# Expert loop reordered: high products ahead of low ones, SiLU ahead of a cast, transposes ahead of the last up product

**Trace summary.** One profiled execution on the slowest core, in us unless ns is written; L12 is line 12 of the kernel. 1 busy time (PEld: TensorE's weight loads), 2 busy tenths in 40 slices (PEclk: granted clock), 3 DMA queues, 4 the chain that ended last, 5 costly groups with the idle time before them and its releaser, 6 DMA issues. The chain is left out here.

```text
span 3120.3 us, 39719 instructions
## 1 busy us (share of the span) xinstructions
PE 2535.2 (81%) x13702; PEld 2037.7 (65%) x13703; DVE 1786.3 (57%) x1935; ACT 1148.3 (37%) x1532; POOL 940.0 (30%) x736
## 2 busy tenths in 40 slices
PE   2599838889489889946899999998998959988872
PEld 1479725658378788835776676685685549887762
DVE  6488765536575666563337437437436553557676
ACT  0421133341354555543223223224123433555663
POOL 0132049964032222230025107107105101232333
PEclk8799969999699999975898998999998879999996
DMA  9411003351475676551222222313203143558776
GB/s 396 154 41 42 13 31 105 122 182 34 165 274 207 245 266 249 208 216 56 70 85 78 88 85 84 81 51 120 86 28 121 48 170 134 212 192 308 268 288 224
DMA packets 121385, 454.46 MB, mean 146 GB/s; under 512 B 11824, under 2 KB 45104, under 8 KB 93648
## 3 DMA queue, kind: packets, MB, share of 16 engines
q1 hardware_dynamic: 102416, 376.73, 33.8%
q0 software_dynamic: 18880, 76.55, 6.8%
HBM read 395.96 MB, written 65.67 MB: 148 GB/s over the span
## 5 line engine op out<-in xcount | busy, mean ns | idle before, releaser
L195 PE MATMUL ps<-w_low,x_high 128*128 128x256 f32 x1504 | 436.5, 290 | 19.4 <-DVE x_low L836 18.7
L196 PE MATMUL ps<-w_high,x_low 128*128 128x256 f32 x1504 | 426.4, 283 | 0.0
L197 PE MATMUL ps<-w_high,x_high 128*128 128x256 f32 x1504 | 426.2, 283 | 0.0
L826 DVE TENSOR_TENSOR w_low<-w_raw,w_high 128x2048 fp32r<-128x2048 f32 x160 | 408.3, 2578 | 26.5 <-ACT w_high L772 25.1
L772 ACT CAST w_high<-w_raw 128x2048 fp32r<-128x2048 f32 x184 | 347.9, 1907 | 126.3 <-DMA w_raw<-in_experts 125.3
L2088 POOL TENSOR_SCALAR work<-work,small 128x256 f32<-128x256 f32 x128 | 162.9, 1273 | 578.4 <-DMA work<-acs_rows 332.4
L195 PEld LDWEIGHTS ps<-w_low,x_high 128*128 128x128 f32 x1504 | 289.2, 192 | 37.6 <-issue 33.0
L196 PEld LDWEIGHTS ps<-w_high,x_low 128*128 128x128 f32 x1504 | 289.4, 192 | 0.3
L197 PEld LDWEIGHTS ps<-w_high,x_high 128*128 128x128 f32 x1504 | 289.0, 192 | 0.0
L195 PE MATMUL ps<-ssm_h_low,piece_high 128*128 128x512 f32 x640 | 255.4, 399 | 20.0 <-DVE piece_low L2195 20.0
L196 PE MATMUL ps<-ssm_h_high,piece_low 128*128 128x512 f32 x640 | 252.0, 394 | 0.0
(11 more groups left out here) (408 smaller groups left out, 5593.7 us busy)
## 6 DMA issues: line engine op xcount, KB each, us to landing
w_raw<-in_experts SPq DMA_DIRECT2D x192, 1024.0 KB, 6.3
work<-in_ada_w SPq DMA_DIRECT2D x6, 4096.0 KB, 18.7
work<-in_ada_w SPq DMA_DIRECT2D x96, 256.0 KB, 2.8
yrows<-work POOLq DMA_DIRECT2D x47, 512.0 KB, 3.0
work<-acs_rows SPq DMA_DIRECT2D x32, 512.0 KB, 7.8
work<-in_ssm_xbc SPq DMA_DIRECT2D x24, 512.0 KB, 3.4
work<-x_parked SPq DMA_DIRECT2D x24, 512.0 KB, 3.3
x_parked<-work SPq DMA_DIRECT2D x24, 512.0 KB, 2.6
```

The lines of the kernel that those rows point to most:

```text
L195: nc.tensor.matmul(out_, lh, rl, start=start, stop=False)
L196: nc.tensor.matmul(out_, ll, rh, start=False, stop=False)
L197: return nc.tensor.matmul(out_, lh, rh, start=False, stop=stop)
L826: nc.vector.tensor_tensor(wlo[:, q], raw[:, slot[q]], whi[:, q].bitcast(f32), ALU.subtract).then_inc(lo_done, 1)
```

**Old kernel.**

| | before |
|---|---|
| time, median of 3 | 3119.3 us |
| profiled execution, its time | 3121.95 us |
| profiled execution, its span | 3120.3 us |
| PE busy | 2535.2 us (81%) |
| DVE busy | 1786.3 us (57%) |
| ACT busy | 1148.3 us (37%) |
| POOL busy | 940.0 us (30%) |
| granted PE clock, 2800 to 3065 us | 0.98 |
| DMA busy there | 0.74 |

**Reference program.**

```python
def _moe(h, router_w, router_bias, w_gate, w_up, w_down):
    expert, w = _route(h, router_w, router_bias)     # two experts of 16 for each token
    ...
    xs = h[slot_t].reshape(n_chunks, MOE_CHUNK, d)   # tokens gathered by expert

    def expert_block(args):
        xc, e = args
        return (jax.nn.silu(xc @ w_gate[e]) * (xc @ w_up[e])) @ w_down[e]

    ys = lax.map(expert_block, (xs, chunk_e))
    ...
    y = jnp.einsum('tk,tkd->td', w, y_pair.reshape(t, TOP_K, d).astype(jnp.float32))
```

**Patch.** TensorE runs each hidden product pass by pass (eight high by high, eight with the low part of x, eight with the low part of the weights), waits for a high part before the first pass and for a low part only before the last, and does the same in the down products, now by halves of the hidden values. The transposes of the next rows go ahead of the last up product, and up 1 is no longer cut in two. ScalarE runs the first SiLU ahead of the cast of piece 4, which moves from the end of the preceding chunk to an expert's first chunk, and the next rows' scaling ahead of the casts of pieces 0 and 5. VectorE moves the low part of piece 1 ahead of its copy of the output, that of piece 3 into the expert's first chunk, and that of piece 5 behind the low part of the hidden values. GpSimd keeps the low part of piece 0.

```diff
@@ -710,15 +710,32 @@
                             last = nc.tensor.transpose(ps[:, k // 4, (k % 4) * P:(k % 4 + 1) * P], xg[:, k * P:(k + 1) * P], ident)
                         last.then_inc(turned, 1)
 
-                    def hidden(j, e, q, done, ks=range(KD)):
-
-                        if ks[0] == 0:
-                            wait_lo(pe, e, q)
-                        for k in ks:
-                            w = slice(k * FH, (k + 1) * FH)
-                            last = three_passes(ps[:, q, 0:FH], xhi[:, k], xlo[:, k], whi[:, q, w], wlo[:, q, w], k == 0, k == KD - 1)
-                        if ks[-1] == KD - 1:
-                            last.then_inc(done, 1)
+                    def wait_hi(e, q):
+
+                        if q == 0:
+                            pe.wait_ge(hi_first, e + 1)
+                        elif q == 5:
+                            pe.wait_ge(hi_last, e + 1)
+                        else:
+                            pe.wait_ge(hi_done, e * 4 + q)
+
+                    def hidden_highs(e, q):
+
+                        wait_hi(e, q)
+                        for k in range(KD):
+                            nc.tensor.matmul(ps[:, q, 0:FH], xhi[:, k], whi[:, q, k * FH:(k + 1) * FH], start=(k == 0), stop=False)
+
+                    def hidden_low_x(q):
+
+                        for k in range(KD):
+                            nc.tensor.matmul(ps[:, q, 0:FH], xlo[:, k], whi[:, q, k * FH:(k + 1) * FH], start=False, stop=False)
+
+                    def hidden_low_w(e, q, done):
+
+                        wait_lo(pe, e, q)
+                        for k in range(KD):
+                            last = nc.tensor.matmul(ps[:, q, 0:FH], xhi[:, k], wlo[:, q, k * FH:(k + 1) * FH], start=False, stop=(k == KD - 1))
+                        last.then_inc(done, 1)
 
                     def transpose_hidden(j, h):
                         pe.wait_ge(a_ready, j * 2 + h + 1)
@@ -726,36 +743,48 @@
                             last = nc.tensor.transpose(ps[:, 4 + h, f * P:(f + 1) * P], a_[:, h, f * P:(f + 1) * P], ident)
                         last.then_inc(ta[h], 1)
 
-                    def down(e, h, col):
-
-                        for f in range(2):
-                            w = slice(f * D + col * HALF, f * D + (col + 1) * HALF)
-                            last = three_passes(ps[:, 6 + col], ahi[:, 2 * h + f], alo[:, 2 * h + f], whi[:, 4 + h, w], wlo[:, 4 + h, w],
-                                         h == 0 and f == 0, h == 1 and f == 1)
+                    def down(h, a, w, first=False, end=False):
+
+                        for col in range(2):
+                            for f in range(2):
+                                n_ = slice(f * D + col * HALF, f * D + (col + 1) * HALF)
+                                last = nc.tensor.matmul(ps[:, 6 + col], a[:, 2 * h + f], w[:, 4 + h, n_], start=(first and f == 0), stop=(end and f == 1))
                         return last
 
                     transpose_rows(0)
 
                     def body(e, j, first, ahead):
+                        pe.wait_ge(xhi_ready, j + 1)
+                        hidden_highs(e, 0)
                         pe.wait_ge(xlo_ready, j + 1)
-                        hidden(j, e, 0, gd[0])
-                        hidden(j, e, 1, ud[0])
-                        hidden(j, e, 2, gd[1])
-                        hidden(j, e, 3, ud[1], range(KD // 2))
+                        hidden_low_x(0)
+                        hidden_low_w(e, 0, gd[0])
+                        for q, done in ((1, ud[0]), (2, gd[1])):
+                            hidden_highs(e, q)
+                            hidden_low_x(q)
+                            hidden_low_w(e, q, done)
                         transpose_hidden(j, 0)
-                        hidden(j, e, 3, ud[1], range(KD // 2, KD))
-                        pe.wait_ge(alo_ready, j * 2 + 1)
-                        wait_lo(pe, e, 4)
+                        transpose_rows(j + 1)
+                        hidden_highs(e, 3)
+                        hidden_low_x(3)
+                        hidden_low_w(e, 3, ud[1])
+                        pe.wait_ge(ahi_ready, j * 2 + 1)
+                        wait_hi(e, 4)
                         pe.wait_ge(y_act, j + 1)
                         pe.wait_ge(y_dve, j + 1)
-                        down(e, 0, 0)
+                        down(0, ahi, whi, first=True)
+                        pe.wait_ge(alo_ready, j * 2 + 1)
+                        down(0, alo, whi)
                         transpose_hidden(j, 1)
-                        transpose_rows(j + 1)
-                        down(e, 0, 1)
+                        wait_lo(pe, e, 4)
+                        down(0, ahi, wlo)
+                        pe.wait_ge(ahi_ready, j * 2 + 2)
+                        wait_hi(e, 5)
+                        down(1, ahi, whi)
                         pe.wait_ge(alo_ready, j * 2 + 2)
+                        down(1, alo, whi)
                         wait_lo(pe, e, 5)
-                        down(e, 1, 0)
-                        down(e, 1, 1).then_inc(d_done, 1)
+                        down(1, ahi, wlo, end=True).then_inc(d_done, 1)
 
                     chunks(pe, body)
 
@@ -796,22 +825,22 @@
                     act.sem_inc(y_free, 1)
                     h_part(0)
                     x_hi(0)
-                    split_hi(0, 4, None)
 
                     def body(e, j, first, ahead):
                         silu(j, 0)
+                        first(lambda: split_hi(e, 4, None))
+                        a_hi(j, 0)
                         silu(j, 1)
+                        h_part(j + 1)
                         ahead(lambda: split_hi(e + 1, 0, j + 1))
-                        a_hi(j, 0)
                         first(lambda: split_hi(e, 5, None))
                         a_hi(j, 1)
-                        h_part(j + 1)
                         x_hi(j + 1)
                         ahead(lambda: split_hi(e + 1, 1, j + 1))
                         act.wait_ge(d_done, j + 1)
                         act.wait_ge(y_free, j + 1)
                         nc.scalar.copy(ysb[:, 0:HALF], ps[:, 6]).then_inc(y_act, 1)
-                        ahead(lambda: [split_hi(e + 1, q, j + 1) for q in (2, 3, 4)])
+                        ahead(lambda: [split_hi(e + 1, q, j + 1) for q in (2, 3)])
 
                     chunks(act, body)
 
@@ -850,21 +879,21 @@
                     split_lo(0, 2)
                     h_part(0)
                     x_lo(0)
-                    split_lo(0, 3)
 
                     def body(e, j, first, ahead):
                         gated(j, 0)
-                        first(lambda: split_lo(e, 4))
+                        first(lambda: [split_lo(e, 3), split_lo(e, 4)])
                         a_lo(j, 0)
                         gated(j, 1)
+                        h_part(j + 1)
+                        a_lo(j, 1)
                         first(lambda: split_lo(e, 5))
-                        a_lo(j, 1)
-                        h_part(j + 1)
                         x_lo(j + 1)
+                        ahead(lambda: split_lo(e + 1, 1))
                         dve.wait_ge(d_done, j + 1)
                         dve.wait_ge(y_free, j + 1)
                         nc.vector.tensor_copy(ysb[:, HALF:D], ps[:, 7]).then_inc(y_dve, 1)
-                        ahead(lambda: [split_lo(e + 1, q) for q in (1, 2, 3)])
+                        ahead(lambda: split_lo(e + 1, 2))
 
                     chunks(dve, body)
```

**Outcome.** The edit cost 3.5% of the run time.

The changed kernel takes 3227.26 us (3226.38 to 3228.13) against 3118.94 us for the kernel before: ratio 1.0349, 95% interval 1.0333 to 1.0366, or 108 us more.

The account below looks back on a forecast made before the run. The prediction took TensorE's chunk time as the bound, with gathered rows and late low parts replacing the removed waits. It summed +35, +15 and -15 us to about +30, giving 3147 us, range 3080 to 3185.

Parts of the forecast that it names:

- Direction and mechanism: TensorE at the next rows' transposes: rows asked for 9.3 us into a chunk land near 15; slower 0.65.
- The later chunks of longer experts: Chunks after an expert's first, with an early output copy and a quiet queue, gain 1 us each, -15 in all.
- First chunks of longer experts: Opening chunks of experts with several chunks pay about 1 us each, +15 in all.
- One-chunk experts: Experts with a single chunk come to some 26.5 us, 2 more; with about 17 such, +35 us.
- The forecast tail of some 11 us: One-chunk experts: TensorE's 8.7 us of work after the rows' transposes becomes about 11 through late low parts.
- That collision: One-chunk experts: GpSimd's low part (4.96 us) beside VectorE's fifth, which took 4.99 instead of 2.28 us.
- What the change saves: TensorE's waits for low parts of weights (45.2 us) and hidden values (38.4) shrink; 2 to 3 us a chunk.
- The forecast's three terms: Whole kernel: one-chunk experts +35 us, first chunks of longer experts +15, their later chunks -15, taken as about +30.

**Why the prediction was wrong in its number and right in its direction.**

The measured outcome, 3.5% slower, is caused by TensorE standing for the next chunk's gathered rows in the first chunk of each expert. With only their transposes and scaling put back the kernel took 3124.06 us against 3227.26; with the order kept and only the gather issued earlier it took 3105.92 us. TensorE's wait for rows was 21.6 us before, 129.8 after, and 21.3 with the early gather.

Times within a chunk are counted from the start of ScalarE's copy of the preceding output. The tail is the time from the start of the scaling of the next rows, right behind their transposes, to the next such copy. The loops have 17 experts of a single chunk and 13 of several.

- **Direction and mechanism: right.** The forecast was that the rows, asked for some 9 us into a chunk, land near 15 us because VectorE's copy of the output ends 3.3 us after the last product instead of 0.7. Measured over the 30 chunks that open an expert, the copy ends 2.8 us after ScalarE's has started, 0.4 before the change, and the rows land at 14.2 us. In one-chunk experts and first chunks the scaling of the rows begins 16.0 and 15.4 us in, about as early as before (16.3 and 16.4) although its place in the order is some 5 us earlier: the gather sets it. Where the chunk before left the copy on time and the queue quiet, it begins at 9.7.
- **The later chunks of longer experts: right.** Forecast 1 us less for each, 15 in all; measured 19.37 to 18.32 and 18.88 to 18.33 us, 14 us in all.
- **First chunks of longer experts: the step that failed most.** Forecast +1 us each and 15 in all; they went from 20.62 to 25.25 us, 60 us in all over 13. The forecast gave this term no sum. Its own terms, rows at 15 us, 1.0 us of transposes and 8.7 us of work behind them, add up to 24.7 us, 4.1 more than these chunks took before. GpSimd's low part does not fall in them, so they had been short: the tail was 4.2 us. With the transposes ahead of the last up product it was 9.8 us, and the rows came hardly sooner to pay for it.
- **One-chunk experts: too small.** Forecast +2 us, +35 for 17; measured 24.18 to 27.69, +60. The forecast tail of some 11 us was 11.65, with the low part of piece 5 standing for GpSimd's as forecast. That collision is no new cost of the change, though: before, VectorE's 4.99 us beside GpSimd's 4.96 was the same, and the tail of 7.9 us held it.
- **The clock: a term put at nothing.** The forecast has no cost for what a wait does to TensorE's clock. In one chunk a wait of 8.63 us let the granted clock fall from 1.00 to 0.50, and it stayed there for about 5 us after work resumed. For the same products TensorE was busy 952.7 us over the two loops after (462.36 and 490.36) and 913.9 before (444.68 and 469.27), at a mean granted clock of 0.90 and 0.89 against 0.98 and 0.96. So some 39 us, an estimate, is slower work, on top of 108 us more of waiting. The Trainium skill, "TensorE: Matmul & The Clock Gate", in its part on the HAM clock gate, has the array at 1.2 GHz when idle and at 2.4 GHz when busy; the windows agree, with 0.50 and 1.00, and 0.58 only in the one in which it rose.
- **What the change saves: some 42 us.** Wait and clock come to 147 us and the spans differ by 104.3, so about 42 us of the old waits did go, by this estimate. The forecast had taken 2 to 3 us a chunk as what could be saved, well over twice that. It read TensorE's 45.2 us of waits for low parts of weights and its 38.4 us for low parts of hidden values as two losses. They are in the main one: the first is counted on the weight loads and the second on the products, in the same pauses. In the stage from 2525 to 3065 us TensorE had only 71 us without work in all, and one of the pauses reads, in the kernel before:

```profile
2917.96 0.19 PEld L195 LDWEIGHTS ps<-w_low,hidden_high 128*128 128x128 f32 x1 [2.80 <-DVE w_low L826]
2917.96 0.49 PE L195 MATMUL ps<-w_low,hidden_high 128*128 128x512 f32 x1 [2.38 <-DVE hidden_low L846]
```

  The kernel with the rows' steps put back, in which the gather still costs 58 us in the loops, only equals the one before. Taking that wait away with an earlier gather made it 26 us slower: its waits for the high part of the rows and for low parts of weights grew by 43 us, and ScalarE's for the loads from 136.6 to 166.6 us.
- **The late copy alone** was worth 29 us (3198.2 us with it put back), and **the early transposes alone** cost 38 us on the old order (3160.65 against 3122.21). In the changed kernel the place of the transposes and the scaling costs 103 us: an earlier request and a later issue on one and the same transfer widen one gap.
- **The range**, 3080 to 3185 us, missed 3227 for these reasons: 45 us too little in first chunks, 25 too little in one-chunk experts, both with the slower clock in them. The forecast's three terms, +35, +15 and -15, also add up to 35 and not to the 30 that it went on with.

**What to carry to other kernels.**

Before a consumer moves up in an engine's order, find what issues its data and how long that takes to land under load; here 9.6 us in the mean in the chunks that opened an expert before the change, which the old place covered and the new one did not. Work that another engine now does ahead of the step that releases that transfer must be charged to the same gap. Price each kind of iteration from its own rows, count a pause once when both the products and the weight loads list it, and add to a long wait of TensorE the slow work behind it.

**What the runs showed of the hardware that was not expected.**

- After 8.63 us without work TensorE did its next eight transposes in 1.97 us, against 1.09 at full clock, and over the two loops the same products took 39 us more of busy time, at a mean clock of 0.90 and 0.89 where it had been 0.98 and 0.96.
- The instruction that issues the gather took 3.06 us at 2994.29 us, beside a low part of VectorE at 2994.20, and 0.99 us where VectorE was idle:

```profile
3023.93 0.99 POOL L680 DMA_INDIRECT work<-hrows,small  x1 [0.82 <-POOL small L677]
```

  It ended 0.87 us after that low part. The Trainium skill, "SBUF — State Buffer", section "SBUF: two separate sides", has VectorE, with two inputs in SBUF, and a GpSimd instruction that reads SBUF take one pair of ports in turn, held by whoever starts first for the whole instruction. The trace agrees: VectorE's low part, begun 1.98 us after GpSimd's in the changed kernel with the early gather, took 4.76 us instead of 2.28 and ended 2.16 us after it. In the same section the Trainium skill has GpSimd unable to write a transfer's descriptors while VectorE runs in a 2-port mode. The gather's 3.06 against 0.99 us looks the same, but no run here shows in which mode the low part ran.
- Issuing the gather earlier in the kernel before, with nothing waiting for it, cost 28 us in 3124. ScalarE's waits for the loads rose from 125.3 to 149.5 us, and TensorE's for the product with SiLU's result from 19.6 to 51.2 us.
